# Six rotary rotations move from TensorE's matmuls to half-swapped copies on ScalarE

## The chip, the cores and the metric

The program runs on one core of a Trainium2 chip. A core has a matrix engine (TensorE, PE in the profile; PEld is its weight load), a vector engine (VectorE, DVE), an activation engine (ScalarE, ACT), a general engine (GpSimd, POOL) and a queue engine that here issues nearly all transfers (SyncE, SP). Each works through its own list of instructions in order; they wait for one another on semaphores. TensorE writes to PSUM, eight banks of 128 x 512 floats; all else is read and written in the on-chip memory of 128 partitions. The metric is device time in microseconds (us) of one execution. Everything is float32.

## The reference

Two transformer blocks in a row over one sequence of 256 tokens of width 1024. The first has two layers: a recurrence with a forgetting attention, then dilated attention beside sliding-window attention with sinks; each is followed by attention over a memory and an MLP. The second block joins a normed grouped attention with a gated delta rule, and ends in a mixture of 16 experts. Rotary positions occur twice, and they are all that the change touches:

```
def rope(x, pos):                       # first block, layer 2: dilated and sliding heads
    half = x.shape[-1] // 2
    ...
    x1, x2 = xf[..., :half], xf[..., half:]
    return jnp.concatenate([x1 * cos - x2 * sin, x2 * cos + x1 * sin], axis=-1)

def rope_axis(x, pos):                  # second block
    ...
    x1, x2 = xf[..., : d // 2], xf[..., d // 2 :]
    rot = jnp.concatenate([-x2, x1], axis=-1)
    return (xf * cos + rot * sin).astype(x.dtype)

def axial_rope(x, row, col):
    hd = x.shape[-1] // 2
    return jnp.concatenate([rope_axis(x[..., :hd], row), rope_axis(x[..., hd:], col)], axis=-1)
```

A head has 64 features. In the first kind a feature's partner is 32 features away. In the axial kind the first 32 features turn by the token's row and the last 32 by its column, so a partner is 16 features away. Query and key may be permuted alike inside a head without changing their products.

## The kernel before, in words

Activations lie feature-major: a tile holds 128 features on the partitions (two heads of 64) and 256 tokens along the row; `xT` is the residual, `hT` the normed input. Weights stream through six slots of 2 MB (`ring`); SyncE loads a unit as soon as TensorE has read the one before in its slot. `arena`, `side`, `more` and `extra` are scratch tiles whose parts are reused from stage to stage. The order of work on each engine is the order in which the code of that engine's block stands; there is no scheduler. A PSUM bank is handed out by `fill` on TensorE: the next of banks 0 to 3 in turn, or a named one; the reader frees it (`free`), and `copied(engine, name)` waits for that.

Two forms of rotation stand side by side before. For `ROTATED[0]` to `ROTATED[3]` (the dilated queries and keys) ScalarE's `swap_halves` copies each 32-partition half of a head onto the other half's place, in four copies per group of 256 features, and VectorE's `rotate_swapped` multiplies the copy by a sine with its sign, the original by the cosine, and adds. For groups 4, 5 and 6 (sliding-window queries and keys) and for the three groups `rotg0` to `rotg2` of the second block, TensorE multiplies by a constant 128 x 128 matrix of ones and signs (`rot1`, `rot2`), and VectorE's `rotate` combines the product in PSUM.

The first place is the attention `paired(CD, ...)`. Its eight items are pairs of heads: four dilated, four sliding. On TensorE an item is scores (64-row matmuls), `turn` (transposes of the scaled probabilities, L706), and `weigh` (probabilities times values); between them stand projections of outputs already there (L635), from item 1's second half on. On VectorE it is masked maxima (L2405, L2411) and scaling of rows (L2418, L2421). On ScalarE it is exponentials, then two copies of transposed probabilities (128x384) that `weigh` waits for, then two output copies (128x128). Rotations 4 to 6 stand ahead of all this, around the last key product `cd_kd`; only item 4 and later use them.

The second place is just ahead of the grouped attention of the second block. Query and key columns are normed by VectorE (`qn0` to `qn2`, L3195); TensorE computes gate groups of 16 products of 128x256 (`gates`); ScalarE takes the tanh of the delta gate `dz`; VectorE also solves a triangular system in many small steps (`substitute`). `gqa_ready` waits for all ten rotations.

Of the kernel before, what the change touches and what calls it, by code (L numbers as in the profile page):

```python
# [13 lines left out]
P = 128  # L14
# [39 lines left out]
def constants():  # L54
# [14 lines left out]
    def rotation(width, sign):  # L69

        m = np.zeros((P, P))
        h = width // 2
        for o in range(P):
            if o % width < h:
                m[o + h, o] = sign
            else:
                m[o - h, o] = 1.0
        return m

    put("rot1", rotation(64, 1.0))  # L80
    put("rot2", rotation(32, -1.0))
# [8 lines left out]
    where = np.where((i % 64 < 32)[:, None], np.floor(pos / 64)[None, :], (pos % 64)[None, :]).astype(np.float32)  # L90
    ang = where * fr[i % 16][:, None]
    put("cos2", np.cos(ang))
    put("sin2", np.sin(ang))
# [21 lines left out]
def dense_units(a):  # L115
# [33 lines left out]
    for c0 in (1280, 768, 1792, 0):  # L149
        unit(a["w_in_2"], 0, D, c0, 512)  # L150
    unit(a["w_kv_2"], 0, D, 0, 384)
# [12 lines left out]
def program(nc, a, out, plan):  # L164

    ctx = ExitStack()
    with ctx:
# [53 lines left out]
        zr, ra, rb = view(arena, 6144, 14, S), view(arena, 9728, 2, S), view(arena, 10240, 2, S)  # L221
# [19 lines left out]
        ra2, rb2 = view(arena, 4096, 2, S), view(arena, 4608, 2, S)  # L241
# [202 lines left out]
        def mixer_block(which):  # L444
            at_ = 4 if which == "kc" else 8
            return [zr[:, at_ + 2 * f:at_ + 2 * f + 2, TOK[t]] for t in range(TT) for f in range(2)]
# [51 lines left out]
        def _(pe):  # L498
# [724 lines left out]
            twice("cd_kd", w, lambda: turned(4, 5))  # L1223
            turned(6)
# [629 lines left out]
        def _(act):  # L1854
# [478 lines left out]
        def _(dve):  # L2333
# [62 lines left out]
            def paired(items, more_=None):  # L2396
# [26 lines left out]
                if more_ is not None:  # L2423
                    more_()
# [1049 lines left out]
```

## Time and profile before

| what | value |
|---|---|
| median of 3 runs | 1600.83 us (1598.69 to 1602.64) |
| span of the profiled execution | 1598.7 us; its own time is that, the lowest of the three |
| TensorE busy | 1432.2 us, 90% of the span |
| VectorE, ScalarE busy | 765.2 us (48%), 298.3 us (19%) |
| chain that ended last | TensorE 73%, transfers 22% |
| transfers | 396.53 MB; 53 to 309 GB/s in most of the first 1000 us, 426 to 429 in most of the last 400 |

A row of a timeline gives the start and the length in microseconds, engine, source line, operation, the tiles written and read, and how many instructions it merges; a bracket is the idle time ahead of it and who ended it. One float32 matmul of the program counts as two instructions in these rows. Lengths of merged TensorE rows overlap a little, so the start of the next row is the better measure of what a piece takes. All line numbers in the rows are those of the kernel before.

### The profile page before, as it was taken

To read this page: it belongs to the slowest core of one execution; us is meant where nothing else is said; L and a number is where in the kernel's file an instruction comes from. 1 tells how busy PE (TensorE), PEld (TensorE's weight loads), DVE (VectorE), ACT (ScalarE), POOL (GpSimd) and SP (SyncE) were. 2 spreads that over 40 slices of the span, in tenths; PEclk is the share of its full clock that TensorE was granted. 3 is DMA by queue.
4 is the path that set the end of the run, shared out by engine and by line. 5 is a ranking of instruction groups with operands and counts; after the bars stand their busy time and mean duration, and the time that the engine had idled before them with its cause. 6 is when DMAs were issued, how large, how long until landed. Compare 5 with 4: busy or idle time off the path is not lost.

```text
span 1598.7 us, 23486 instructions
## 1 busy us (share of the span) xinstructions
PE 1432.2 (90%) x9986; PEld 1118.7 (70%) x9986; DVE 765.2 (48%) x1564; ACT 298.3 (19%) x748; POOL 29.3 (2%) x51
## 2 busy tenths in 40 slices
PE   9999999999999999999999999999987557666555
PEld 8779989998888799899988878788743112213111
DVE  6637617878676466188786587833320000000000
ACT  1332012220032520122200242332211000000000
POOL 0000000000002000000000012000000000000000
PEclk9999999999999999999999999999999887878887
DMA  9525415767434054158675104246899999999997
GB/s 393 230 80 204 166 53 215 286 250 271 187 137 163 20 211 158 53 224 309 240 283 208 53 1 131 107 133 268 356 370 426 427 426 429 426 428 426 427 427 320
DMA packets 47464, 396.53 MB, mean 248 GB/s; under 512 B 16384, under 2 KB 20224, under 8 KB 22656
## 3 DMA queue, kind: packets, MB, share of 16 engines
q1 hardware_dynamic: 45888, 393.53, 61.6%
q8 instruction: 80, 1.31, 0.3%
q10 hardware_dynamic: 1472, 1.49, 0.3%
q14 instruction: 24, 0.20, 0.0%
HBM read 392.38 MB, written 2.63 MB: 247 GB/s over the span
## 4 chain that ended last, share of the span: by engine, by line
PE 73%; DMA 22%; DVE 2%; SPq 1%; ACT 1%; issue 0%; DVEq 0%; ACTq 0%
PE pb L535 30%; DMA ring<-in_w_experts 20%; PE pb L1131 12%; PE pb L1095 11%; PE pb L635 7%; PE pb L1006 5%; PE pb L1039 3%; DMA cons<-in_w_experts 2%; PE pb L1180 2%; PE pb L934 1%; PE pb L1206 1%; SPq L1792 1%; PE pb L706 1%; DVE arena L3102 0%; DMA cols<-in_cols 0%
## 5 line engine op out<-in xcount | busy, mean ns | idle before, releaser
L535 PE MATMUL pb<-hT,ring 128*128 128x256 f32 x768 | 175.2, 385 | 0.0
L535 PEld LDWEIGHTS pb<-hT,ring 128*128 128x128 f32 x768 | 145.0, 192 | 25.9 <-issue 6.1
L535 PE MATMUL pb<-ring,hT 128*32 128x512 f32 (+2 forms) x704 | 109.5, 665 | 49.6 <-DMA ring<-in_w_experts 48.4
L3381 DVE SCALAR_TENSOR_TENSOR side<-side,pb 128x256 f32<-128x256 f32 x16 | 6.7, 421 | 273.5 <-ACT side L1856 273.5
L635 PE MATMUL pb<-arena,ring 128*128 128x256 f32 x512 | 118.2, 382 | 0.0
L535 PEld LDWEIGHTS pb<-ring,hT 128*32 128x32 f32 (+1 forms) x704 | 32.6, 130 | 117.4 <-issue 64.5
L1856 ACT ACTIVATE arena<-pb 128x512 f32<-128x512 f32 (+4 forms) x124 | 54.1, 457 | 309.4 <-PE pb L535 118.0
L635 PEld LDWEIGHTS pb<-arena,ring 128*128 128x128 f32 x512 | 94.9, 190 | 14.6 <-issue 2.9
L1856 ACT ACTIVATE side<-pb 128x256 f32<-128x256 f32 (+2 forms) x58 | 23.2, 407 | 404.1 <-PE pb L535 387.3
L535 PE MATMUL pb<-arena,hT 128*32 128x512 f32 x248 | 43.7, 829 | 41.0 <-DMA arena<-in_w_experts 26.0
L535 PE MATMUL pb<-arena 128*64 128x128 f32 (+4 forms) x464 | 60.9, 331 | 0.8 <-ACT arena L1856 0.8
L2706 DVE CUSTOM_DVE_ANT_0 ring<-ring,arena,cols 128x1024 f32<-128x1024 f32 x48 | 59.2, 1280 | 0.0
L535 PEld LDWEIGHTS pb<-arena,hT 128*32 128x32 f32 x248 | 7.7, 131 | 72.2 <-DMA arena<-in_w_experts 37.2
L1131 PE MATMUL pb<-ring,arena 128*128 128x256 f32 x256 | 58.2, 379 | 0.0
L1131 PE MATMUL pb<-arena,hT 128*128 128x256 f32 x256 | 57.9, 379 | 0.0
L1131 PE MATMUL pb<-ring,hT 128*128 128x256 f32 x256 | 57.9, 379 | 0.0
L3393 DVE TENSOR_TENSOR side<-pb,rstd 128x256 f32<-128x256 f32 x16 | 6.8, 425 | 104.9 <-PE pb L535 104.9
L535 PE MATMUL pb<-ring,side 128*32 128x256 f32 x576 | 44.1, 459 | 13.2 <-DMA ring<-in_w_experts 8.3
L535 PEld LDWEIGHTS pb<-arena 128*64 128x64 f32 (+2 forms) x464 | 43.9, 168 | 15.7 <-issue 11.7
L1095 PE MATMUL pb<-hT,ring 128*128 128x128 f32 x448 | 54.6, 275 | 0.0
L1131 PEld LDWEIGHTS pb<-arena,hT 128*128 128x128 f32 x256 | 48.6, 190 | 6.6
L1131 PEld LDWEIGHTS pb<-ring,hT 128*128 128x128 f32 x256 | 48.6, 190 | 6.6
(479 smaller groups left out, 2478.8 us busy)
## 6 DMA issues: line engine op xcount, KB each, us to landing
ring<-in_w_dense SPq DMA_DIRECT2D x85, 2048.0 KB, 7.8
ring<-in_w_experts SPq DMA_DIRECT2D x54, 2048.0 KB, 45.3
arena<-in_w_experts SPq DMA_DIRECT2D x18, 2048.0 KB, 44.4
extra<-in_w_experts SPq DMA_DIRECT2D x10, 2048.0 KB, 44.2
cons<-in_w_experts SPq DMA_DIRECT2D x9, 1024.0 KB, 44.7
arena<-in_w_experts SPq DMA_DIRECT2D x9, 1024.0 KB, 42.1
ring<-in_w_experts SPq DMA_DIRECT2D x4, 1024.0 KB, 7.0
ring<-in_w_dense SPq DMA_DIRECT2D x2, 1536.0 KB, 6.5
```

Of the source, the lines that this page charges most:

```text
L535: return nc.tensor.matmul(o, l, r, start=st, stop=sp)
L635: last = nc.tensor.matmul(proj["banks"][c // 2][:, (c % 2) * S:(c % 2 + 1) * S], w[:, k, (c % 4) * P:(c % 4 + 1) * P], yT[:, k, :], start= ...
L706: last = nc.tensor.transpose(ps[:, c:c + P], pr2[:, n % 4, qb, kb * P:(kb + 1) * P], ident)
L934: last = nc.tensor.matmul(ps[b][:, j * S:(j + 1) * S], w[:, k, (2 * b + j) * P:(2 * b + j + 1) * P], raw_x[:, k, :], start=k == 0 and j == ...
L1006: last = nc.tensor.matmul(ps[b][:, o:o + P], lhs[x][:, k, f * P:(f + 1) * P], rhs[x][:, k, :], start=x in "156" and f == 0 and k == 0, sto ...
L1039: last = nc.tensor.matmul(pv[j[0]][:, FEAT[j[1]]], rows_[l](k), cols_[r](k), start=k == 0 and n < 4, stop=k == 3, skip_group_check=True)
L1095: last = nc.tensor.matmul(ps[b][:, o:o + P], lhs[x][:, k, f * P:(f + 1) * P], rhs[x][:, k, :], start=x in "156" and f == 0 and k == 0, sto ...
L1131: last = nc.tensor.matmul(pq[j[0]][:, FEAT[j[1]]], rows_[l](k), cols_[r](k), start=g == 0 and k == 0 and n < 4, stop=g == 3 and k == 3, sk ...
L1180: last = nc.tensor.matmul(ps[b][:, o:o + P], lhs[x][:, k, f * P:(f + 1) * P], rhs[x][:, k, :], start=x in "156" and f == 0 and k == 0, sto ...
L1206: last = nc.tensor.matmul(pv[b][:, FEAT[side_]], rows_[l][:, k, :], cols_[r][:, k, :], start=k == 0 and n < 4, stop=k == 3, skip_group_che ...
L1856: return nc.scalar.activation(o, i, f, **kw)
L2706: ins = V.tensor_tensor_reduce(out=w, in0=w, in1=c_row, scale=1.0, scalar=col("b_ada", 4 * i + f), op0=ALU.mult, op1=ALU.add, accum_out=mo ...
```

## The change

The copy form takes over everywhere. `turned` and its matmuls go from TensorE, and so do the three `rotg` matmuls. ScalarE swaps group 4 after the value copies and ahead of the first probability copies, group 5 behind item 0 and group 6 behind item 1. VectorE rotates group 4, 5 and 6 behind items 0, 1 and 2. At the second place ScalarE makes twelve copies ahead of the tanh of `dz`. The unrotated sliding queries and keys (`zd`) and VectorE's scratch row (`ra`) move from `arena` to `extra`, which is idle then. For the axial kind, weight columns and norm gains are permuted in each head so that partners lie 32 rows apart, and the sine table gets its sign. The two rotation matrices are no longer filled in, but their room in the constants stays.

```
-        zr, ra, rb = view(arena, 6144, 14, S), view(arena, 9728, 2, S), view(arena, 10240, 2, S)
+        zr, zd, ra = view(arena, 6144, 8, S), view(extra, 0, 6, S), view(extra, 1536, 2, S)
...
-        ra2, rb2 = view(arena, 4096, 2, S), view(arena, 4608, 2, S)
+        ra2 = view(arena, 4096, 2, S)
+        swapped2 = [view(arena, at, 2, S) for at in (4608, 9232, 9744)]
...
+        def unrotated(r):
+            return zr[:, 2 * r:2 * r + 2, :] if r < 4 else zd[:, 2 * r - 8:2 * r - 6, :]
... (TensorE)
-            def turned(*rs):
-
-                for r in rs:
-                    copied(pe, *(("cd_kd0", "cd_kd1") if r == 6 else ("cd_qd0", "cd_qd1")))
-                    ps = fill(f"rot{r}")
-                    mark(mm(ps, con("rot1"), zr[:, 2 * r:2 * r + 2, :], True, True), f"rot{r}")
...
-            twice("cd_kd", w, lambda: turned(4, 5))
-            turned(6)
+            twice("cd_kd", w)
...
             gates(0, 0, 1)
-            for r in range(3):
-                copied(pe, f"qn{r}")
-                ps = fill(f"rotg{r}", 5 + r)
-                mark(mm(ps, con("rot2"), PAIRS[r], True, True), f"rotg{r}")
             gates(1, 0, 1)
... (ScalarE)
-                    fn(ROTATED[r][p:p + 32], zr[other:other + 32, 2 * r:2 * r + 2, :], ACT.Copy).then_inc(swapped, 1)
+                    fn(ROTATED[r][p:p + 32], unrotated(r)[other:other + 32], ACT.Copy).then_inc(swapped, 1)
...
-            paired(CD, lambda c: yT[:, c, :], first_=copy_values)
+            def copy_values_and_swap():
+
+                copy_values()
+                copied(act, "cd_qd0", "cd_qd1")
+                swap_halves(4)
+
+            def swap_more(i):
+
+                if i == 0:
+                    swap_halves(5)
+                elif i == 1:
+                    copied(act, "cd_kd0", "cd_kd1")
+                    swap_halves(6)
+
+            paired(CD, lambda c: yT[:, c, :], more_=swap_more, first_=copy_values_and_swap)
...
                 copy(f"av{t}", gv[:, t, :], lambda ps: ps[:, 0:P])
+            for r in range(3):
+                copied(act, f"qn{r}")
+                for p in range(0, P, 32):
+                    other = p + 32 if p % 64 == 0 else p - 32
+                    fn(swapped2[r][p:p + 32], PAIRS[r][other:other + 32], ACT.Copy).then_inc(swapped, 1)
... (VectorE)
-            def paired(items, more_=None):
-                for item in items:
+            def paired(items, more_=None, behind=None):
+                for i, item in enumerate(items):
...
+                    if behind is not None:
+                        behind(i)
...
-                else:
-                    rotate(f"rot{r}", zr[:, 2 * r:2 * r + 2, :], ROTATED[r], "cos1", "sin1", ra, rb)
-            paired(CD)
+
+            def rotate_behind(i):
+
+                if i < 3:
+                    dve.wait_ge(rot_ready, 4 + i)
+                    rotate_swapped(4 + i)
+
+            paired(CD, behind=rotate_behind)
...
-                copied(dve, f"qn{r}")
-                rotate(f"rotg{r}", z, z, "cos2", "sin2", ra2, rb2)
+                both = lambda t: con(t).unsqueeze(1).broadcast_to([P, 2, S])
+                dve.wait_ge(swapped, 4 * (8 + r))
+                V.tensor_tensor(ra2, z, both("cos2"), ALU.mult)
+                link(V.tensor_tensor(swapped2[r], swapped2[r], both("sin2"), ALU.mult))
+                V.tensor_tensor(z, ra2, swapped2[r], ALU.add).then_inc(rot_ready, 1)
... (the weights, outside the program)
+    def halves_apart(w):
+
+        n = w.shape[-1] // HD
+        return w.reshape(-1, n, 2, 2, 16).transpose(0, 1, 3, 2, 4).reshape(w.shape)
...
+    weights["w_q_2"] = halves_apart(a["w_in_2"][0][:, 0:512])
```

How the instructions stand is shown at two engines of the first place. First TensorE, before, from the first `cd_kd` product (hT with ring) over two rotations (cons, 128x512), the second product and the third rotation to the scores of item 0:

```order
L535 MATMUL pb<-hT,ring 128x256 [waits bank_freed3,slot_loaded5]
L535 MATMUL pb<-hT,ring 128x256 x7
L535 MATMUL pb<-arena,cons 128x512 [waits bank_freed0,bank_freed7,bank_freed6]
L535 MATMUL pb<-arena,cons 128x512 [waits bank_freed1,bank_freed7,bank_freed6]
L535 MATMUL pb<-hT,ring 128x256 [waits bank_freed2]
L535 MATMUL pb<-hT,ring 128x256 x7
L535 MATMUL pb<-arena,cons 128x512 [waits bank_freed3,bank_freed2]
L535 MATMUL pb<-arena 128x128 [waits bank_freed5,bank_freed4,rotated]
```

and the same stretch in the change:

```order
L527 MATMUL pb<-hT,ring 128x256 [waits bank_freed3,slot_loaded5]
L527 MATMUL pb<-hT,ring 128x256 x7
L527 MATMUL pb<-hT,ring 128x256 [waits bank_freed0]
L527 MATMUL pb<-hT,ring 128x256 x7
L527 MATMUL pb<-arena 128x128 [waits bank_freed5,bank_freed4,rotated]
```

The three rotations and the wait for the copied key are gone, and the second product takes bank 0 where it took bank 2.

Next ScalarE, before, from the exponentials of item 0 (waits row_max) over the value copies (128x128) and the probability copies (128x384) to item 1:

```order
L1856 ACTIVATE arena,sml<-arena,sml 128x128 [waits row_max]
L1856 ACTIVATE arena,sml<-arena,sml 128x256
L1856 ACTIVATE arena<-pb 128x128 [waits bank_filled0]
L1856 ACTIVATE arena<-pb 128x128 [waits bank_filled1]
L1856 ACTIVATE arena<-pb 128x384 [waits bank_filled6]
L1856 ACTIVATE arena<-pb 128x384 [waits bank_filled7]
L1856 ACTIVATE arena,sml<-arena,sml 128x128 [waits row_max]
```

and in the change, up to the probability copies of item 1:

```order
L1836 ACTIVATE arena<-pb 128x128 [waits bank_filled1]
L1836 ACTIVATE arena<-pb 128x128 [waits bank_filled2]
L1836 ACTIVATE arena<-extra 32x512 [waits bank_freed7,bank_freed6]
L1836 ACTIVATE arena<-extra 32x512 x3
L1836 ACTIVATE arena<-pb 128x384 [waits bank_filled6]
L1836 ACTIVATE arena<-pb 128x384 [waits bank_filled7]
...
L1836 ACTIVATE arena<-pb 128x128 [waits bank_filled6]
L1836 ACTIVATE arena<-pb 128x128 [waits bank_filled7]
L1836 ACTIVATE arena<-extra 32x512 x4
L1836 ACTIVATE arena<-pb 128x384 [waits bank_filled6]
```

Four copies of 32x512 stand between the value copies and the probability copies of item 0, and four more between the output copies of item 0 and the probability copies of item 1.

Last VectorE in the change, at the end of item 0 (scaled rows) and the start of item 1 (maxima, ISA):

```order
L2417 RECIPROCAL sml<-sml 128x2 [waits probs_raw]
L2420 TENSOR_SCALAR arena<-arena,sml 128x128 [waits dve_step]
L2420 TENSOR_SCALAR arena<-arena,sml 128x256
L3051 TENSOR_TENSOR extra<-extra,cons 128x512 [waits halves_swapped,rotated]
L3052 TENSOR_TENSOR arena<-arena,cons 128x512
L3053 TENSOR_TENSOR arena<-arena,extra 128x512 [waits dve_step]
L2404 ISA arena,sml<-pb,cons 128x128 [waits bank_filled4]
```

The rotation, with its wait for the swapped halves, stands ahead of item 1's maxima; before, the maxima follow the scaled rows at once.

## Rows read from the trace of the kernel before

**Rows 1.** The page's chain that ended last, shares of the span by engine.

```profile
PE 73%; DMA 22%; DVE 2%; SPq 1%; ACT 1%; issue 0%; DVEq 0%; ACTq 0%
```

**Rows 2.** Timeline of TensorE, first place: start, length, line, operation, tiles, count.

```profile
503.17 1.88 PE L535 MATMUL pb<-arena,cons 128*128 128x512 f32 x4
504.88 3.62 PE L535 MATMUL pb<-hT,ring 128*128 128x256 f32 x16
509.02 1.10 PE L535 MATMUL pb<-arena,cons 128*128 128x512 f32 x2 [0.52 <-issue]
510.05 0.93 PE L535 MATMUL pb<-arena 64*128 64x128 f32 x8
...
514.67 0.93 PE L535 MATMUL pb<-arena 64*128 64x128 f32 x8
515.53 0.87 PE L706 MATMUL pb<-cons,arena 128*128 128x128 f32 x6
517.24 1.73 PE L535 MATMUL pb<-arena 128*64 128x128 f32 x20 [0.84 <-ACT arena L1856]
...
532.19 1.89 PE L635 MATMUL pb<-arena,ring 128*128 128x256 f32 x8
534.01 0.88 PE L535 MATMUL pb<-arena 128*64 128x128 f32 x12
```

**Rows 3.** Timeline of ScalarE: swap copies, end of exponentials, value copies, probability copies.

```profile
465.01 5.20 ACT L1856 ACTIVATE arena<-arena 32x512 f32<-32x512 f32 x8
...
514.71 0.19 ACT L1856 ACTIVATION_READ_ACCUMULATOR arena<-arena,sml 128x1 f32 x1
514.80 0.42 ACT L1856 ACTIVATE arena<-pb 128x128 f32<-128x128 f32 x2
516.11 0.87 ACT L1856 ACTIVATE arena<-pb 128x384 f32<-128x384 f32 x2 [0.89 <-PE pb L706]
```

**Rows 4.** Timeline of VectorE: one rotation's first and last operation, then item 0.

```profile
495.88 0.68 DVE L3059 TENSOR_TENSOR arena<-arena,cons 128x512 f32<-128x512 f32 x1
...
497.20 0.69 DVE L3061 TENSOR_TENSOR arena<-arena 128x512 f32<-128x512 f32 x1
...
512.16 0.28 DVE L2405 CUSTOM_DVE_ANT_0 arena<-pb,cons 128x128 f32<-128x128 f32 x1
...
515.13 0.55 DVE L2421 TENSOR_SCALAR arena<-arena,sml 128x128 f32<-128x128 f32 x2
```

**Rows 5.** Timeline of TensorE, second place: rotations, gate groups, first scores.

```profile
999.54 1.88 PE L535 MATMUL pb<-side,cons 128*128 128x512 f32 x4
...
1002.11 13.98 PE L535 MATMUL pb<-hT,ring 128*128 128x256 f32 x64
1016.02 1.14 PE L535 MATMUL pb<-arena,side 64*128 64x256 f32 x8
```

**Rows 6.** Timeline of VectorE, second place: last norm, first rotation, gate products.

```profile
987.07 0.74 DVE L3195 SCALAR_TENSOR_TENSOR arena<-arena,cols,pb 128x512 f32<-128x512 f32 x1
...
1000.70 0.69 DVE L2930 TENSOR_TENSOR arena<-side,cons 128x512 f32<-128x512 f32 x1 [3.66 <-PE pb L535]
...
1006.74 1.28 DVE L3221 SCALAR_TENSOR_TENSOR arena<-more,pb 128x512 f32<-128x512 f32 x2
```

**Rows 7.** TensorE after a wait; then windows (length, busy by engine, granted clock, DMA).

```profile
926.35 2.00 PE L535 MATMUL pb<-sml,cons 128*128 128x8 f32 x12 [2.67 <-DVE sml L3139]
...
927.00:928.00 1.00, 1.00 (x8) 1.00 (x7) 0.96 (x3) 0.53 (x1) 0.00 (x0) 0.60 0.00 0
...
933.00:934.00 1.00, 1.00 (x4) 0.82 (x3) 0.93 (x3) 0.00 (x0) 0.00 (x0) 0.50 0.00 0
```

**Rows 8.** Timelines of ScalarE and TensorE at the delta outputs and the attention-up product.

```profile
1096.14 1.21 ACT L1856 ACTIVATE side<-pb 64x512 f32<-64x512 f32 x2 [1.41 <-PE pb L535]
...
1096.31 3.70 PE L535 MATMUL pb<-side,ring 128*128 128x256 f32 x16
```

**Rows 9.** Window of the last phase: length, busy by engine, clock, DMA share, GB/s.

```profile
1143.00:1599.00 456.00, 299.44 (x2618) 118.81 (x2617) 41.69 (x106) 35.33 (x97) 0.00 (x0) 0.85 0.97 406
```

More of the change, by code:

```diff
@@ L67, in constants @@
     put("ehd", np.arange(16)[None, None, :] == 2 * np.arange(DC)[None, :, None] + (i // HD)[:, None, None])
[L69 to L75, printed above, removed]
-            else:
[L77 to L81, printed above, removed]
     s, t = i[:, None], i[None, :]
@@ L89, in constants @@
     fr = np.float32(10000.0) ** (-(np.arange(16, dtype=np.float32) * np.float32(2.0) / np.float32(32)))
[L90 removed]
+    where = np.where((i % 32 < 16)[:, None], np.floor(pos / 64)[None, :], (pos % 64)[None, :]).astype(np.float32)
     ang = where * fr[i % 16][:, None]
     put("cos2", np.cos(ang))
[L93 removed]
+    put("sin2", np.sin(ang) * np.where(i % 64 < 32, -1.0, 1.0)[:, None])
     q = np.arange(S)[:, None]
@@ L148, in dense_units @@
                 modulation()
-    for c0 in (1280, 768, 1792, 0):
+    for c0 in (1280, 768, 1792):
         unit(a["w_in_2"], 0, D, c0, 512)
+    unit(a["w_q_2"], 0, D, 0, 512)
     unit(a["w_kv_2"], 0, D, 0, 384)
@@ L444, in mixer_block @@
         def mixer_block(which):
-            at_ = 4 if which == "kc" else 8
-            return [zr[:, at_ + 2 * f:at_ + 2 * f + 2, TOK[t]] for t in range(TT) for f in range(2)]
+            z, at_ = (zr, 4) if which == "kc" else (zd, 0)
+            return [z[:, at_ + 2 * f:at_ + 2 * f + 2, TOK[t]] for t in range(TT) for f in range(2)]
+        def unrotated(r):
+            return zr[:, 2 * r:2 * r + 2, :] if r < 4 else zd[:, 2 * r - 8:2 * r - 6, :]
         def hid_count(layer, i):
@@ L2157, in _ @@
             for g in range(2):
-                copy(f"cd_kd{g}", zr[:, 12 + g, :], lambda ps: ps[:, 0:S])
+                copy(f"cd_kd{g}", zd[:, 4 + g, :], lambda ps: ps[:, 0:S])
             def copy_values():
@@ L2924, in add_square @@
                     ins.then_inc(sum_ready, 1)
-            def rotate(name, z, dst, cs, sn, ta, tb):
-                ps, free = full(dve, name)
-                both = lambda t: con(t).unsqueeze(1).broadcast_to([P, 2, S])
-                V.tensor_tensor(ta, z, both(cs), ALU.mult)
-                V.tensor_tensor(tb, pairs(ps), both(sn), ALU.mult).then_inc(free, 1)
-                copied(dve, name)
-                V.tensor_tensor(dst, ta, tb, ALU.add).then_inc(rot_ready, 1)
             cross(0)
@@ L3058, in rotate_swapped @@
                 dve.wait_ge(swapped, 4 * (r + 1))
-                V.tensor_tensor(ra, zr[:, 2 * r:2 * r + 2, :], both("cos1"), ALU.mult)
+                V.tensor_tensor(ra, unrotated(r), both("cos1"), ALU.mult)
                 link(V.tensor_tensor(ROTATED[r], ROTATED[r], both("sin1"), ALU.mult))
@@ L3419 @@
         "c": as_cols(a["c_2"]), "b_ada": as_cols(a["b_ada_2"]), "conv2_w": as_cols(a["conv_w_2"]),
-        "q_norm": as_cols(np.tile(a["q_norm_w_2"].ravel(), 2)), "k_norm": as_cols(np.tile(a["k_norm_w_2"].ravel(), 2)),
+        "q_norm": as_cols(np.tile(halves_apart(a["q_norm_w_2"].reshape(1, HD)).ravel(), 2)),
+        "k_norm": as_cols(np.tile(halves_apart(a["k_norm_w_2"].reshape(1, HD)).ravel(), 2)),
         "dn_norm": as_cols(np.tile(a["dn_norm_w_2"].ravel(), 2)),
```

5 lines of the change are left out of this document (2 added, 3 removed).

## The prediction

> **What bounds the kernel now.** I read the chain of waits first: which engine's work ends it, and what share [rows 1]. Nearly three quarters of the span is TensorE; the next is the weight transfers of the last phase. So a microsecond of TensorE ahead of that phase is worth one at the end only where TensorE is the last to be ready, and that has to be read at the two places the change touches. The windows say what happens behind them: from 1143 us on, the transfer engines are busy 97% of the time [rows 9], and those transfers are released, slot by slot, by TensorE's reading. A front part that ends x later starts them x later. I therefore carry every shift through to the end at full size.
>
> The timeline of TensorE at the first place (the dilated and sliding-window attention, about 503 to 537 us) shows two different regimes [rows 2]. Ahead of the first item the engine is busy without a gap, except for 0.52 us in front of the last rotation. In the first items it waits: weighing item 0 starts 0.84 us late because of ScalarE, and no projection fills the gap, since the code has none for items 0 and 1 until the outputs exist. Later items run from one TensorE instruction to the next. At the second place (999 to 1016 us) TensorE never waits [rows 5].
>
> **The first place, what goes.** Rotations 4 and 5 take TensorE from 503.17 to 504.88, 1.71 us. Rotation 6 with its wait takes from the end of the product before it (504.88 + 3.62 = 508.50) to 510.05, 1.55 us [rows 2]. Together 3.26 us. VectorE's three rotations before item 0 go as well; they were what made its first maxima start at 512.16, after scores that ended at 510.05 + 0.93 = 510.98 [rows 2, 4]. So the scores of item 0 come at 506.79, VectorE starts on them at 507.72, those of item 1 are issued at 511.41, and item 0's transposes run from 512.27 to 513.14.
>
> **The first place, what comes.** Four copies of 32x512 per rotation, twelve in all, on ScalarE. Their price has a row: eight took 5.20 us, 0.65 each, 2.60 per rotation [rows 3]. I take it unchanged for a source in another tile of the same memory. One rotation on VectorE, three operations with the sine from the copy, runs from 495.88 to 497.89, 2.01 us [rows 4]. ScalarE's copies are queued ahead of the probability copies of items 0, 1 and 2, and each VectorE rotation, placed behind an item, waits for them and holds back the maxima of the next item. That is a ring: copies (ScalarE), rotation (VectorE), maxima (VectorE), exponentials (ScalarE), output copies, next swap copies. Before, one item took VectorE 3.52 us from first maximum to last scaled row (512.16 to 515.13 + 0.55), and the exponentials were done 2.74 us after that start (514.71 + 0.19) [rows 3, 4]. With these:
>
> Item 0: exponentials done at 510.5; the second value copy needs TensorE's product, which ends about 511.4, so it is done at 511.6; swap copies to 514.2; the two probability copies (0.87) to 515.1; TensorE starts weighing 0.26 after that (516.11 + 0.87 against 517.24), at 515.35. That is still 1.9 us early, though TensorE has stood idle for 2.2 us.
> Item 1: VectorE rotates from 514.2 to 516.2, then starts; exponentials done at 518.95; two output copies (0.42, like the pair of that shape in the rows) to 519.4; swap copies to 522.0. VectorE, done with its rows at 519.7, waits for them and rotates to 524.0.
> Item 2: exponentials done at 526.75, output copies 527.15, swap copies 529.75, rotation to 531.75.
> Item 3: rows scaled at 531.75 + 3.52 = 535.27; then TensorE has half of its transposes left (0.43 of 0.87) and one projection (532.19 to 534.01, 1.82), and weighs at 537.5. Before it did so at 534.01 [rows 2].
>
> So the place is 3.5 us late: 3.26 us taken off TensorE, and about 6.8 us of new waiting behind the ring. From item 3 on no swap is left and TensorE is again the last; the 3.5 stays.
>
> The Trainium skill puts an ACTIVATE with immediate scale and bias at 186 ns plus 0.833 ns per element, and lets back-to-back ones overlap by 93 ns (page ScalarE: Activation LUTs, section What ACT_TABLE_LOAD costs). For 512 elements that would be an estimated 0.52 us each, 2.1 per rotation, and the place would be some 2.0 us late instead of 3.5. The trace does not agree for these 32-row copies, 0.65 each, and decides.
>
> **The second place.** Three rotations with 128x512 go: TensorE from 999.54 to 1002.11, 2.57 us [rows 5]. TensorE's next need of a rotated head is at 1016.02, which becomes 1013.45. VectorE's rotations waited 3.66 us for TensorE until 1000.70 [rows 6]. Twelve copies now stand on ScalarE ahead of the tanh of the delta gate. Even if all twelve began only when the last normed head is written, at 987.07 + 0.74 = 987.81, they would end at 995.6, ahead of 997.04 (1000.70 less 3.66), where VectorE arrives. So its rotations no longer wait, finish about 1003, and the gate products that started at 1006.74 start about 1003.1. The third gate group needs the first one's bank. Two groups fill 1002.11 to 1016.02, 6.95 each, so it would be wanted at 999.54 + 6.95 = 1006.5; the bank is free half of 1.28 after 1003.1, near 1004 [rows 5, 6]. I cost the twelve copies at nothing; the cover is ScalarE's idle time and VectorE's old wait. Gain 2.57 us.
>
> **The bank order.** TensorE hands out four PSUM banks in turn. Three fills fewer at the first place shift every later turn by one. I followed the waits: only one looks worse. The attention-up product that starts at 1096.31 used a bank freed by the first pair of ScalarE copies, and now uses one freed by the pair that starts at 1096.14; the first of that pair ends at 1096.14 + 0.61 = 1096.75 [rows 8]. That costs about 0.5 us, and the product is on the path.
>
> **Moved tiles.** The unrotated query block and the scratch row of VectorE lie in another tile, whose first transfer is far later. The axial layout is a permutation of columns made outside the program; it adds no instruction. Both nothing. The two rotation matrices are still carried in the constants as zeros, so no transfer shrinks.
>
> **Sum.** +3.5 - 2.57 + 0.5 = +1.4 us. The profiled execution spans 1598.7 us, which is the lowest of the three times shown (1598.69), with nothing to add around it; by it the changed kernel would take 1600.1. The median of the runs is 2.1 us higher, 1600.83, so I forecast 1602.2.
>
> **Rivals.**
>
> The copies hide. If ScalarE's copies and VectorE's rotations fitted beside TensorE at the first place, only what is removed would count: -3.26 - 2.57 + 0.5 = -5.3, 1595.5 us. For it: both engines are idle for long stretches of these places. Against it: items 0 to 2 are just where TensorE already waited on ScalarE [rows 2], and the order puts each group of copies ahead of a copy that TensorE needs. It decides if the waits in items 0 to 3 stay near their old 0.84 us. Chance 0.10.
>
> The clock falls at the first place, and the kernel gets slower. Before, TensorE stood idle for 2.67 us in front of 926.35; in the window from 927 the granted clock went to half (1.2 of 2.4 GHz), and it was still half in the window up to 934 [rows 7], some 6.7 us, though TensorE worked all that time; that is 3.35 us of lost work where TensorE is the last. The new waits of 2.2 us in item 0 and others in items 1 and 2 are of that kind. Two such stretches, 13.4 us, lose 6.7 us of work, of which about 30% falls into waits that are there anyway: 4.7 us more, 1606.9. One stretch that coincides with the ring costs between 0 and 3.3 and stays within the forecast's own range or close to it. Against it: each new wait is shorter than those 2.67 us. It decides from half a clock over more than 7 us between 512 and 540. The Trainium skill speaks for this rival: it describes a gate that lowers the array's clock when the array was idle and raises it only after sustained work (TensorE: Matmul & The Clock Gate, section What's actually happening); the trace agrees with the fall at 927. Chance 0.20.
>
> The second place gives nothing back. If the tanh behind the twelve copies came late enough to hold the last gate group, the 2.57 would be lost: 1604.8. It needs ScalarE to be 2.5 us later than worked out. Chance 0.07.
>
> **How the numbers follow.** My forecast holds 0.63, with its own range 1599.5 to 1605. About 0.3%, 4.8 us, is what can be told from no change. The hiding copies lie beyond that on the fast side, nearly all of their 0.10 (0.09). On the slow side are most of the clock case (0.15), and small parts of the last rival and of the forecast (0.06). That leaves 0.70 for no difference. The range runs from 1597.5, halfway to the fast case, to 1607, which takes in the clock case's own figure.
>
> **What would show it.** TensorE without rotation groups at both places; weighing item 0 about 1.9 us earlier and item 3 about 3.5 us later than before (less whatever shift the run has ahead of 503 us); ScalarE with four 32x512 copies between the value copies and the first probability copies; VectorE idle before rotations 5 and 6, released by ScalarE. At the second place a gate group right behind a gate group, and VectorE's rotations without a wait. I am wrong if the waits at the first place don't grow, if the place ends earlier than before, or if the granted clock is not 1.00 there.

## The result, and the profile after

The changed kernel takes 1602.91 us (median of 13 runs, 1601.13 to 1604.85), the kernel before on the same chips 1599.70 (13 runs, 1598.59 to 1602.64). The ratio is 1.0019, 95% interval 1.0012 to 1.0026: 1.9 to 4.2 us slower, inside what the prediction called no difference. The forecast was 1602.2.

| | before | after |
|---|---|---|
| span of the profiled execution | 1598.7 us | 1602.8 us |
| time of that execution | not known apart | 1604.85 us |
| TensorE busy | 1432.2 us | 1435.6 us |
| ScalarE busy | 298.3 us, 748 instructions | 313.2 us, 772 instructions |
| weighing of item 3 starts | 534.01 us | 537.77 us |
| first scores of the grouped attention | 1016.02 us | 1017.19 us |
| attention-up product | 1096.31 us | 1100.30 us |

TensorE runs 12 matmul instructions fewer (9974 against 9986). Its busy time is higher all the same in this execution and lower in a second one of the changed kernel (1429.9 us); three executions of the kernel before range from 1430.1 to 1434.8, so this total tells little. The chain of the page after, which answers to [rows 1], gives TensorE two per cent less and VectorE, ScalarE and "issue" one more each. One per cent is 16 us, more than the whole change, so what the change does is read from the timelines:

```profile
PE 71%; DMA 22%; DVE 3%; ACT 2%; SPq 1%; issue 1%; DVEq 0%; ACTq 0%
```

**The first place.** The run is 0.23 us later than that of before when it arrives (a product starts at 499.94 instead of 499.71, the row of before just below), so 0.23 is taken off each shift below.

```profile
499.71 3.62 PE L535 MATMUL pb<-hT,ring 128*128 128x256 f32 x16
```

The timeline of TensorE after, the answer to [rows 2] (start, length, line, operation, tiles, count; in brackets the idle time ahead and who ended it):

```profile
499.94 7.07 PE L527 MATMUL pb<-hT,ring 128*128 128x256 f32 x32
506.94 0.93 PE L527 MATMUL pb<-arena 64*128 64x128 f32 x8
...
511.57 0.93 PE L527 MATMUL pb<-arena 64*128 64x128 f32 x8
512.42 0.88 PE L698 MATMUL pb<-cons,arena 128*128 128x128 f32 x6
515.86 0.88 PE L527 MATMUL pb<-arena 128*64 128x128 f32 x12 [2.56 <-ACT arena L1836]
518.13 1.41 PE L527 MATMUL pb<-arena 64*128 64x128 f32 x8 [1.39 <-DVE sml L2404]
...
523.25 0.88 PE L527 MATMUL pb<-arena 128*64 128x128 f32 x12
...
530.95 0.88 PE L527 MATMUL pb<-arena 128*64 128x128 f32 x12 [0.81 <-ACT arena L1836]
...
537.77 0.88 PE L527 MATMUL pb<-arena 128*64 128x128 f32 x12
```

No rotation is left between the key product and the scores, and the scores of item 0 come 3.11 us earlier. Weighing item 0 waits 2.56 us for ScalarE where it waited 0.84; weighing item 3 is 3.76 late, 3.53 without the 0.23. ScalarE after, with the copies of rotations 4 and 5 (the answer to [rows 3]):

```profile
511.97 2.58 ACT L1836 ACTIVATE arena<-extra 32x512 f32<-32x512 f32 x4
514.58 0.87 ACT L1836 ACTIVATE arena<-pb 128x384 f32<-128x384 f32 x2
517.47 0.40 ACT L1836 ACTIVATE arena<-arena,sml 128x128 f32<-128x128 f32 x1 [2.02 <-DVE sml L2410]
...
519.68 2.58 ACT L1836 ACTIVATE arena<-extra 32x512 f32<-32x512 f32 x4
522.28 0.87 ACT L1836 ACTIVATE arena<-pb 128x384 f32<-128x384 f32 x2
```

And VectorE, which rotates when these copies are done, and only then turns to the next item's maxima (the answer to [rows 4]):

```profile
507.90 0.29 DVE L2404 CUSTOM_DVE_ANT_0 arena<-pb,cons 128x128 f32<-128x128 f32 x1 [7.06 <-PE pb L527]
...
514.66 0.69 DVE L3051 TENSOR_TENSOR extra<-extra,cons 128x512 f32<-128x512 f32 x1 [3.23 <-ACT arena L1836]
...
516.60 0.28 DVE L2404 CUSTOM_DVE_ANT_0 arena<-pb,cons 128x128 f32<-128x128 f32 x1
...
522.36 0.69 DVE L3051 TENSOR_TENSOR extra<-extra,cons 128x512 f32<-128x512 f32 x1 [2.25 <-ACT arena L1836]
```

Read the three together: ScalarE waits for VectorE's maxima (2.02), VectorE for ScalarE's copies (3.23, then 2.25), and TensorE for both. That is the ring. Note also the bracket at 507.90: VectorE stood idle for 7.06 us just ahead of the place, and so did ScalarE in pieces. The windows of TensorE show a thing that the prediction had set as a mark against itself (columns: length, busy time of PE, PEld, DVE, ACT and POOL, then clock, DMA share, GB/s):

```profile
516.00:518.00 2.00, 0.74 (x12) 0.49 (x10) 1.95 (x10) 0.53 (x3) 0.00 (x0) 1.00 0.97 418
518.00:520.00 2.00, 1.78 (x10) 1.12 (x11) 1.49 (x7) 1.98 (x9) 0.00 (x0) 0.61 0.14 53
520.00:522.00 2.00, 2.00 (x9) 1.76 (x8) 0.11 (x1) 1.93 (x4) 0.00 (x0) 0.54 0.00 0
522.00:524.00 2.00, 2.00 (x18) 1.44 (x17) 1.61 (x3) 1.13 (x3) 0.00 (x0) 1.00 0.00 0
```

After the two waits the granted clock goes to about half (1.2 of 2.4 GHz) for some 3.4 us (78% and 92% of the two windows, worked out from their 0.61 and 0.54).

**The second place.** TensorE, VectorE and ScalarE after, the answers to [rows 5, 6]:

```profile
989.36 27.89 PE L527 MATMUL pb<-hT,ring 128*128 128x256 f32 x128
1017.19 1.13 PE L527 MATMUL pb<-arena,side 64*128 64x256 f32 x8
```

```profile
1001.09 0.32 DVE L3203 TENSOR_TENSOR arena<-arena 128x156 f32<-128x156 f32 x1
1001.45 0.69 DVE L3215 TENSOR_TENSOR arena<-side,cons 128x512 f32<-128x512 f32 x1
...
1007.49 1.28 DVE L3221 SCALAR_TENSOR_TENSOR arena<-more,pb 128x512 f32<-128x512 f32 x2
```

```profile
990.27 5.20 ACT L1836 ACTIVATE arena<-side 32x512 f32<-32x512 f32 x8 [3.03 <-DVE side L3192]
995.49 2.58 ACT L1836 ACTIVATE arena<-arena 32x512 f32<-32x512 f32 x4
```

TensorE runs one unbroken row of 128 products into the scores. The copies are done at 998.07, VectorE comes for them at 1001.45 and no bracket stands there. The shift falls from +3.75 us ahead of the place (at 945.13) to +1.17 behind it.

**Behind it.** From 1061 to 1067 this execution lost 2.7 us more, in a stretch the change does not touch:

```profile
1061.98 0.97 PE L527 MATMUL pb<-root_pairs,ring 32*32 32x32 f32 x49
1064.35 0.52 PE L527 MATMUL pb<-root_pairs,ring 32*32 32x32 f32 x15 [1.39 <-issue]
1064.80 2.07 PE L527 MATMUL pb<-hT,ring 128*128 128x256 f32 x4
```

TensorE stops in the middle of 64 like products with nothing to wait for that the profile shows ("issue"), and the four products behind the group take 2.07 us where they took 1.13. Whether that belongs to the change was the first thing to find out.

### The profile page after: what moved, and what is told of

It is laid out like the page before. It is cut to its first block, busy times and chain, and to the rows that moved or that the text cites. A ratio compares the mean times of both kernels' runs of the same rounds, so it can differ in the third digit from the quotient of the medians.

```text
span 1602.8 us, 23481 instructions
## 1 busy us (share of the span) xinstructions
PE 1435.6 (90%) x9974; PEld 1120.1 (70%) x9974; DVE 764.6 (48%) x1564; ACT 313.2 (20%) x772; POOL 28.4 (2%) x51
## 3 DMA queue, kind: packets, MB, share of 16 engines
q8 instruction: 79, 1.29, 0.3%
## 4 chain that ended last, share of the span: by engine, by line
PE 71%; DMA 22%; DVE 3%; ACT 2%; SPq 1%; issue 1%; DVEq 0%; ACTq 0%
PE pb L527 29%; DMA ring<-in_w_experts 20%; PE pb L1123 12%; PE pb L1087 11%; PE pb L627 7%; PE pb L998 5%; PE pb L1031 3%; DMA cons<-in_w_experts 2%; PE pb L1172 2%; ACT arena L1836 1%; DVE arena L3099 1%; PE pb L926 1%; PE pb L1198 1%; SPq L1772 1%; DMA cols<-in_cols 0%
## 5 line engine op out<-in xcount | busy, mean ns | idle before, releaser
L1123 PEld LDWEIGHTS pb<-ring,arena 128*128 128x128 f32 x256 | 48.3, 190 | 6.4
```

The lines of the kernel that those rows point to most:

```text
L1123: last = nc.tensor.matmul(pq[j[0]][:, FEAT[j[1]]], rows_[l](k), cols_[r](k), start=g == 0 and k == 0 and n < 4, stop=g == 3 and k == 3, sk ...
```

## The experiments

All ratios below are against the kernel before on the same chip: 1599.01 us (29 runs) for the two places apart, the early copies and the six tiny products; 1599.04 (32 runs) for the later rotations, the two kernels with the bank order restored and the second round of the changed kernel; 1599.69 (13 runs) for the single copy. Differences in us are taken from the ratio and its interval, and need not be the difference of the two medians.

**The two places apart.** The second place alone: the kernel before with only the axial rotations as copies.

```
-                ps = fill(f"rotg{r}", 5 + r)
-                mark(mm(ps, con("rot2"), PAIRS[r], True, True), f"rotg{r}")
...
+                    fn(swapped2[r][p:p + 32], PAIRS[r][other:other + 32], ACT.Copy).then_inc(swapped, 1)
```

> The kernel before with only the second place changed (axial rotations by twelve half-swapped copies on ScalarE). Theory (prediction): the place gives back 2.57 us and the copies cost nothing: 1597.1 us (1596.3 to 1597.8); TensorE's scores of the grouped attention come 2.57 earlier than before. With a code-loading pause and the half clock behind it as in the changed kernel: 1599.8. Rival: the twelve copies or the gate behind them hold the last gate group, nothing is given back: 1599.7, and the scores come no earlier.

Measured: 1597.59 us, ratio 0.9986 (0.9977 to 0.9995), 0.8 to 3.7 us faster. In its trace TensorE's scores start at 1013.43 instead of 1016.02, 2.59 earlier. The term of -2.57 stands.

The first place alone: the change without that part.

> The changed kernel with the second place put back to rotation products on TensorE. Theory (prediction): first place +3.5, bank order +0.5: 1603.7 us (1602.8 to 1604.6), weighing item 3 about 3.5 us later than before. With the pause at 1061 and the half clock as well: 1606.4. Rival (the first place is not what costs, the second is): 1599.0 to 1600.5.

Measured: 1602.97 us, ratio 1.0025 (1.0016 to 1.0033), 2.6 to 5.3 us slower. Weighing item 3 starts at 537.80, 3.79 later (3.55 without the upstream shift), the attention-up product 3.70 later. The loss of the change is made here.

**Where the ring comes from.** The same work in another order: the copies of groups 4 and 5, and VectorE's rotations of them, ahead of the first item, where both engines stood idle.

```
+            copied(act, "cd_qd0", "cd_qd1")
+            swap_halves(4)
+            copy("cd_kd0", zd[:, 4, :], lambda ps: ps[:, 0:S])
+            swap_halves(5)
+            copy("cd_kd1", zd[:, 5, :], lambda ps: ps[:, 0:S])
...
+                if r < 6:
+                    rotate_swapped(r)
...
+                if i == 2:
+                    rotate_swapped(6)
```

> The changed kernel with the copies of groups 4 and 5 moved ahead of the first item on ScalarE (behind the block copies that feed them, from about 500.9 us, where ScalarE idles 2.67 and 3.07 us), their rotations on VectorE ahead of the first item (where VectorE idles 7.06 us), and rotation 6 behind item 2 instead of item 1's successor, its copies still behind item 1. Theory (the ring of items 0 to 2 is the whole cost of the first place): the place turns from +3.5 to about -3.3 (the 3.26 taken off TensorE stays off), with -2.57 and +0.5 the sum is -5.4: 1594.3 us (1593.3 to 1595.5); with the pause of the changed kernel at 1061 still there 1597.0. Rival 1: ScalarE and VectorE stay the bound at the first place wherever the copies stand, since the work is the same: 1600 to 1603. Rival 2: the lower clock seen at 518 to 522 is the cost of the place: it would stay, 1596 to 1598, with the granted clock at about 0.6 between 510 and 530.

Measured: 1594.87 us, ratio 0.9973 (0.9962 to 0.9984), 2.6 to 6.1 us faster than before: the version that beats both kernels. Its TensorE at the first place:

```profile
514.18 1.73 PE L527 MATMUL pb<-arena 128*64 128x128 f32 x20 [0.83 <-ACT arena L1836]
...
530.95 0.88 PE L527 MATMUL pb<-arena 128*64 128x128 f32 x12
```

The wait ahead of item 0 is back to 0.83, the granted clock stays 1.00 from 512 to 524, and weighing item 3 comes at 530.95, 3.06 before the old kernel's (3.34 without the upstream shift of 0.28). Neither rival holds: the work is the same, it only has other cover. The copies of group 6 still make VectorE wait 2.51 us behind item 2, and nothing on TensorE waits for that.

Next, copies where the change has them, but VectorE's rotations one item later (4 behind item 1, 5 and 6 behind item 2).

```
-                if i < 3:
-                    dve.wait_ge(rot_ready, 4 + i)
-                    rotate_swapped(4 + i)
+                for r in ((), (4,), (5, 6))[i] if i < 3 else ():
+                    dve.wait_ge(rot_ready, r)
+                    rotate_swapped(r)
```

> The changed kernel with the copies where they are, but VectorE's rotations one item later: 4 behind item 1, 5 and 6 behind item 2, so that at two of three places the copies are done before VectorE asks. It tells VectorE's wait (the ring) from the copies' own time on ScalarE. Theory of the ring: VectorE no longer waits behind items 0 and 1, the maxima of items 1 and 2 start 4.0 and about 4 us earlier than in the changed kernel, and weighing item 3 comes 2.5 to 3.7 us earlier (534.0 to 535.3 against 537.77): about 1599.9 to 1600.5, 0 to +1 over before where the changed kernel has +3.1. Rival (ScalarE's 7.7 us of copies are the price, whoever waits): weighing item 3 stays at 537 or later, time +3 over before.

Measured: 1598.88 us, ratio 0.9999 (0.9990 to 1.0008). Weighing item 3 comes at 533.67, 4.10 before the changed kernel's, of which 0.20 is upstream shift and 3.90 the place (more than the 2.5 to 3.7 expected, and the time is lower than the 1599.9 to 1600.5 expected), although ScalarE does the same copies at the same places and item 0 still waits for them. VectorE and TensorE in that run:

```profile
512.32 0.29 DVE L2404 CUSTOM_DVE_ANT_0 arena<-pb,cons 128x128 f32<-128x128 f32 x1 [1.09 <-PE pb L527]
...
517.84 0.68 DVE L3051 TENSOR_TENSOR extra<-extra,cons 128x512 f32<-128x512 f32 x1
...
525.89 0.69 DVE L3051 TENSOR_TENSOR extra<-extra,cons 128x512 f32<-128x512 f32 x1 [0.32 <-ACT arena L1836]
```

```profile
515.66 2.96 PE L527 MATMUL pb<-arena 128*64 128x128 f32 x20 [2.56 <-ACT arena L1836]
...
533.67 0.88 PE L527 MATMUL pb<-arena 128*64 128x128 f32 x12
```

Of VectorE's waits on copies 0.32 is left of 7.7. So it was not ScalarE's 7.7 us of copies but that VectorE, in order, stood in front of a copy not yet made while maxima lay ready behind it. The 2.56 ahead of item 0 stays, being ScalarE's own queue, and so does a low clock behind it (granted 0.50 and 0.68 in the windows from 516 to 520); neither keeps the place late.

And the copies themselves: one straight copy of 128x512 instead of four of 32x512. It leaves out the exchange of the halves.

```
+                if r >= 4:
+                    fn(ROTATED[r], unrotated(r), ACT.Copy).then_inc(swapped, 4)
+                    return
```

> The changed kernel with the four 32x512 copies of each rotation at the first place replaced by one straight copy of 128x512; the halves of these three groups are then not exchanged, so the output differs. It takes away three quarters of the suspected cost. Theory: the price is per instruction and column, not per row, so one copy takes 0.65 us (0.55 to 0.70) where four take 2.58; VectorE's wait behind item 0 falls from 3.23 to about 1.3, and behind items 1 and 2 from 2.25 to about 0.4; weighing item 3 comes 5.3 to 6.8 us earlier than in the changed kernel (531.0 to 532.5), about 3 us below the kernel before (1595 to 1597). Rival (VectorE's three rotations between the items are the price, whatever the copies take): weighing item 3 at 535 or later.

Measured: 1598.29 us, ratio 0.9994 (0.9984 to 1.0004). The first of the three copies in its trace, and TensorE:

```profile
511.69 0.62 ACT L1836 ACTIVATE arena<-extra 128x512 f32<-128x512 f32 x1
```

```profile
513.97 0.88 PE L527 MATMUL pb<-arena 128*64 128x128 f32 x12 [0.83 <-ACT arena L1836]
515.88 1.02 PE L527 MATMUL pb<-arena 64*128 64x128 f32 x8 [1.03 <-DVE sml L2407]
517.39 1.51 PE L698 MATMUL pb<-cons,arena 128*128 128x128 f32 x6 [0.49 <-ACT arena L1836]
518.70 2.54 PE L627 MATMUL pb<-arena,ring 128*128 128x256 f32 x8
...
533.41 0.88 PE L527 MATMUL pb<-arena 128*64 128x128 f32 x12
```

The price goes by instructions: 0.62 for one of 128 rows, straight, 0.65 for one of 32 rows moved to other partitions. VectorE's waits fall to 1.14, 0.16 and 0.16, as expected; but weighing item 3 comes 4.36 earlier than in the changed kernel (4.20 without the upstream shift), not 5.3 to 6.8, and the time is about 1 us below the kernel before, not 3. The miss has a place. The granted clock is 0.65 and 0.50 in the windows from 516 to 520, and between the transposes at 517.39 and the weighing at 521.17 the shift against before goes from -1.64 to -0.60: 1.04 us lost to the clock, on a TensorE that from 521 on runs without gap and can't get it back. With it the shift would be 5.24, at the low end of what was expected.

**The bank order.** The changed kernel, with the turn over the banks set on by three.

```
             twice("cd_kd", w)
+            bank[0] = (bank[0] + 3) % 4
```

> The changed kernel with TensorE's turn over the four PSUM banks set on by three behind the first place, so that every later product gets the bank it had before. Theory (prediction's third term): the attention-up product near 1100 us no longer waits for the later pair of ScalarE copies; its shift against the product ahead of it goes from +0.47 to 0 in the trace, and the time falls by 0.5 against the changed kernel, to about 2.6 over the kernel before (1.4 to 3.8, which the runs can hardly tell from 3.1). Rival: the wait has another cause (the earlier code pause): +0.47 stays. It issues the same number of TensorE instructions as the changed kernel: if the pause near 1061 us belongs to the program, it is there again, over 0.5 us long, with half clock behind it; if it belongs to one execution, it is not.

Measured: 1601.79 us, ratio 1.0012 (1.0003 to 1.0021). The time can't tell 0.5 us (the changed kernel beside it took 1601.76); the trace can. The changed kernel's attention-up product, then that of this one:

```profile
1099.59 0.39 PE L527 MATMUL pb<-sml,cons 128*128 128x16 f32 x2
1100.30 3.72 PE L527 MATMUL pb<-side,ring 128*128 128x256 f32 x16 [0.32 <-ACT side L1836]
```

```profile
1097.09 0.40 PE L527 MATMUL pb<-sml,cons 128*128 128x16 f32 x2
1097.33 3.70 PE L527 MATMUL pb<-side,ring 128*128 128x256 f32 x16
```

0.71 between the two starts in one, 0.24 in the other: 0.47 us. This is the term of [rows 8]. The same 0.32 stands there in all seven traces with the shifted order, and in none of before, of the second place alone and of the two with the order restored. The early version with the bank order restored:

> The kernel with the copies of groups 4 and 5 ahead of the first item, which took 4.1 us off the kernel before, with the bank order of before restored as well. Theory: 0.5 less, 4.6 under before (3.3 to 6.0); no wait at the attention-up product. Rival: the bank order is worth nothing there: 4.1 under before, or less.

Measured: 1595.35 us, ratio 0.9975 (0.9965 to 0.9984); the wait is gone there too (0.25 between the two starts), but the time is no lower than with it, about 4.0 us under before against 4.3, which is what the rival said. So the term stands by the traces, and no time shows it.

**The pause.** Six tiny products restore the number of TensorE's products:

```
+                    if p == 0 and stage == "dil":
+                        for _ in range(6):
+                            mm(ps[0][0:32, 0:1], ident[0:32, 0:32], ident[0:32, 0:1], True, True)
```

> The changed kernel with six tiny products (32x32 weights, one column) added on TensorE ahead of the scores of the first item, so that TensorE again issues as many products as the kernel before; they write to a bank that the scores then overwrite. My sum was +1.4 us, the trace of the changed kernel walks exactly so up to 1040 us (+0.94 net) and then loses 2.7 us between 1061 and 1068: TensorE pauses 1.39 us with nothing to wait for, and its granted clock is 0.51 to 0.64 for some 3 us after. Theory A: the pause is the loading of TensorE's own code, whose block boundary moved by the removed instructions into the transfers of the inverses. Then with the count restored the pause goes: 1601.2 us (1600.2 to 1601.8), no 'issue' pause over 0.5 us at 1055 to 1070, granted clock 1.00 there. Rival B: the pause comes from the later release of the transfers or from chance, and the count has nothing to do with it: 1602.9, pause and half clock still there.

Measured: 1602.85 us, ratio 1.0022 (1.0013 to 1.0031): no gain, and a pause of 0.60 us is still there (the half clock behind it is not), so theory A does not hold as it was put. The time alone would not decide it, as the six products cost some 0.5 us of their own (weighing item 3 is 4.06 later than before without the upstream shift, against 3.53 in the changed kernel). But the pause moves:

```profile
1062.26 0.78 PE L527 MATMUL pb<-root_pairs,ring 32*32 32x32 f32 x37
1063.64 0.63 PE L527 MATMUL pb<-root_pairs,ring 32*32 32x32 f32 x27 [0.60 <-issue]
```

In the changed kernel it stood behind 49 of these 64 products, with twelve instructions more ahead it stands behind 37: twelve fewer. It is tied to the count of TensorE's instructions. Its length is not: in the changed kernel with the bank order restored, which has the same instructions in the same number, no pause stands there and the clock stays at 1.00. The changed kernel once more:

> The changed kernel itself once more, to tell whether the 2.7 us that its trace lost between 1061 and 1068 (pause of 1.39 and 3 us at half clock) belong to the program or to that one execution, and whether the distance from the walked sum (+1.4 against +3.1 measured) holds. If to the program: the pause over 1 us and the half clock again, and about +3.1 (2.0 to 4.2) over before. If to the execution: another pause, and a time that may lie anywhere between +1.4 and +3.1.

Measured: 1601.76 us, ratio 1.0014 (1.0005 to 1.0023), and no pause in its trace: weighing item 3 at 537.54 (+3.53, reaching the place 0.02 earlier than before), +0.95 at the second place's scores, +1.09 behind the attention-up product. And the kernel before, twice more:

> The kernel before once more, for a second trace of it. Its profiled execution spans 1598.7, and executions of this kernel have about 1.8 to 2.0 us between span and time, so it was one of the slower ones (about 1600.5 against a mean of 1599.2). Theory: the kernels of this study seem 1 to 2 us worse than their walked sums because the walk stands on a slow execution of before; then a usual execution is 1 us or more ahead of the first by 1143 us, by less half clock near 930 or a shorter pause near 1065. Rival: the front part is the same to within 0.4 us, the difference lies behind 1143, and the sum itself is 1 us short.

> The same once more, as one more trace can be another slow one: same two theories.

Measured: spans of 1599.4 and 1599.3, times 1601.30 and 1601.21. Both pause, where the first trace of before did not, behind 34 of the 64; the first of them:

```profile
1060.92 0.75 PE L535 MATMUL pb<-root_pairs,ring 32*32 32x32 f32 x34
1062.81 0.66 PE L535 MATMUL pb<-root_pairs,ring 32*32 32x32 f32 x30 [1.14 <-issue]
```

So the first trace was not slow in its front part; it was 1.2 to 1.3 us quicker than these two at 1062. Both theories put down for these runs fall as far as these two go: neither is ahead of the first, and the front part is not the same either. Both are slow executions themselves, against a median of 1599.69. What stands is that the pause belongs to single executions of either kernel: 0, 1.14 and 1.18 behind the 34th product in three of before, 1.39 and 0 behind the 49th in two of after. The change moves it by some instructions; it does not bring it.

## Why the prediction was right, and where it was not

**The first place: right, to 0.1 us.** Predicted +3.5, measured +3.53 in the first trace. The walk held step by step, to 0.3 us at its first step and to 0.15 from there on (measured less 0.23): weighing item 0 at 515.35 against 515.63; swap 5 done at 522.0 against 522.03; rotation 5 done at 524.0 against 524.15; swap 6 done at 529.75 against 529.72; weighing item 3 at 537.5 against 537.54. The copy's price carried over from the older rotations as read, 2.58 for four against 2.60. The ring as the cause is shown by moving VectorE's rotations alone, which took 3.90 back, and by moving the copies of groups 4 and 5 with them, which took 6.87 (both without the upstream shift).

**The second place: right.** Predicted -2.57, measured 3.75 less 1.17, that is -2.58, and -2.59 alone. The copies began at 990.27, ended 3.4 us before VectorE came, and cost nothing.

**The bank order: right, as a wait.** +0.5 predicted, 0.47 measured in the trace, and gone with the order restored; the times can't show it.

**The clock: a mark that failed, in a rival that did not decide.** I had said that I am wrong if the granted clock is not 1.00 at the first place. It was 0.61 and 0.54 from 518 to 522. Yet no two stretches, 13.4 us together, came, and the one that did cost nothing that can be seen, because TensorE had to wait for the ring anyway. In the second run of the changed kernel the low stretch lasted some 6.8 us:

```profile
518.00:520.00 2.00, 2.00 (x11) 1.35 (x12) 1.43 (x6) 1.98 (x9) 0.00 (x0) 0.50 0.05 20
...
522.00:524.00 2.00, 2.00 (x7) 1.31 (x5) 1.85 (x3) 0.89 (x3) 0.00 (x0) 0.61 0.00 0
```

Weighing item 1 came at 524.00 there instead of 523.25, but weighing item 2 at 530.72 instead of 530.95, and weighing item 3 is 3.55 late without the upstream shift, against 3.53 with 3.4 us of half clock. The prediction had let 30% of such a loss fall into waits; here all of it did. With a smaller ring, behind waits of 0.83 and 1.03 us, the clock fell too, and that cost 1.04 us (the run with one copy). In the early version, idle for 0.83 us ahead of the first weighing, it did not fall. The Trainium skill describes such a sequence, a clock lowered when the array idles and raised after sustained work (TensorE: Matmul & The Clock Gate, section What's actually happening); the trace agrees on the fall at 518, behind waits of 2.56 and 1.39 us.

**The step that failed: "with nothing to add around it".** I took the profiled span, 1598.7, for the time of the lowest run, 1598.69, since the two figures agree. The runs after list both: 1604.85 us has a span of 1602.8, and over all later runs the time is 1.7 to 3.0 above the span, in most of them 1.8 to 2.0. The time of the profiled execution of before is thus estimated at about 1600.6, close to the median of the three. The forecast took its offset from that median and was saved by it: 1600.6 + 1.4 is 1602.0. But the median over 13 runs is 1599.70 and over later ones 1599.0, and from there the sum gives 1600.4 to 1601.1, so the nearness of 1602.2 to the result is in part luck: the median of the three runs shown was 1.1 us high, and the sum is some 1.6 us short of what was measured.

**What stays open.** The walk says +1.4, the runs say +3.0 (1.9 to 4.2) and, in the second round, +2.2 (0.8 to 3.7). The second interval includes the sum, the first does not. The two versions with one place changed lie 0.3 and 0 above the sums of their rows (-2.2 against -2.57, 4.0 against 4.0). All the versions with both places changed lie 0.8 to 2.3 above (the early copies -4.3 against -5.4, with the bank order restored -4.0 against -5.9, the later rotations -0.2 against -2.5), each time known to 1.1 to 1.8 us. A single execution scatters as much: from the start of the attention-up product to the end, which the change does not touch, the thirteen traces take 500.0 to 502.8 us, and the two of the changed kernel 502.5 and 500.1. The pauses come on top, and in the second trace of before a half clock from 1092 to 1096 (0.53 and 0.62), and with both its attention-up product starts 2.85 us later than in the first. I can't say from three traces of before and two of after whether such losses are longer on average in the changed kernel. About 1 us of the loss is not accounted for.

**The other rivals.** The copies do not hide where the change puts them, and do where the early version does: that rival had 5.3 us off, and that version has 4.3 (2.6 to 6.1) off. The chance of 0.10 was for the order as written, and right to be small. The second place that gives nothing back did not happen.

## What to carry to other kernels

Work moved off the busiest engine is free only if it stands where its new engine is idle; look in the trace for the bracket that says so (here 7.06 us on VectorE, and 2.67 and 3.07 us on ScalarE, just ahead of the place), and put it there rather than between items that already pass work from engine to engine. On an engine that works in order, the wait of a side job costs what stands behind it, so place the consumer one item later than the producer. And a walk over the waits, instruction by instruction, got the two places right to 0.1 us while a whole run scatters by 2 or more: check terms by their rows, and the sum only by many runs.

## What was not expected of the hardware

TensorE pauses at a fixed count of its instructions, for 0 to 1.72 us by execution (the most in the early version with the bank order restored), and the pause is there in eight of the thirteen traces. The count is not that of the products alone: with the six tiny products the kernel has as many as the kernel before, and the pause stands behind 37 and not behind 34. Nothing in the program is waited for there that the profile shows; the stretch is one of many tiny products (64 in 1.2 to 1.5 us in the traces without a pause). The page has a queue of the kind "instruction", and in windows of 1 us its packet before the pause can be placed (packets, MB, share of the transfer engines' time). In the first trace of before, without a pause, it moves between 1059 and 1060:

```profile
q8 instruction: 1, 0.02, 5.9%
```

In the second, with 1.14 us of pause, none moves then, and one between 1060 and 1061, while TensorE reached the place at the same time to 0.1 us.

The page counts 80 such packets with 1.31 MB before and 79 with 1.29 MB after, 16 KB each. That the pause is TensorE waiting for its own code fits all this, but no run took the loading away, so it is argued, not shown. The Trainium skill tells of code streamed in blocks of 256 instructions and 16 KiB over a queue of its own, with the crossing mostly hidden (Runtime: NRT & Kernel Launch, section Instruction fetch mechanics). The trace agrees with the size; if the pause is such a crossing, it was not hidden in eight of the thirteen traces. Half clock followed some of the pauses (1.39 and 1.33 us) and not others (1.14 and 1.72).

A ScalarE copy of 512 columns costs about the same for 32 rows as for 128 (0.65 and 0.62 us; the one moves to other partitions, the other is straight), so an exchange of halves in four pieces pays four times.
